# A head's gated merge split over two steps of the next head, and its store moved one step

**Trace summary.** The page is one execution under the profiler, slowest core; times in us unless marked ns, Lnnn a source line. Parts: engine busy times, 40 slices in busy tenths (PEclk is TensorE's granted clock), DMA queues, the critical chain, the costliest instruction groups (busy, mean ns, idle before and its releaser), DMA issues.

```text
span 1376.0 us, 25382 instructions
## 1 busy us (share of the span) xinstructions
PE 1264.2 (92%) x9168; PEld 1101.7 (80%) x9168; DVE 992.5 (72%) x1497; ACT 741.3 (54%) x1323; POOL 121.3 (9%) x83
## 2 busy tenths in 40 slices
PE   5778989999999999999999987999399999999966
PEld 4778989999999999999999875877278887888832
DVE  4624457587585875758757667799879998999948
ACT  2344333455454544545445455323359898999835
POOL 0522200000000000000000000000011111111042
PEclk9799999999999999999999998999679999999988
DMA  9797445234342343423334334363378999555776
GB/s 319 232 322 238 132 127 110 63 90 121 97 133 57 95 118 94 132 65 98 110 93 130 109 112 121 126 215 141 119 266 272 338 329 367 184 210 179 274 257 199
DMA packets 220326, 233.63 MB, mean 170 GB/s; under 512 B 26390, under 2 KB 193114, under 8 KB 220091
## 3 DMA queue, kind: packets, MB, share of 16 engines
q1 hardware_dynamic: 204971, 177.55, 42.1%
q0 software_dynamic: 6976, 25.23, 5.5%
q10 hardware_dynamic: 8280, 29.51, 5.4%
HBM read 177.20 MB, written 46.82 MB: 163 GB/s over the span
## 4 chain that ended last, share of the span: by engine, by line
PE 71%; DVE 13%; ACT 4%; DMA 4%; SPq 3%; issue 3%; POOL 1%; ACTq 0%; DVEq 0%; POOLq 0%
PE AB L1075 11%; PE AB L1076 10%; PE AB L1079 10%; PE S L964 6%; PE S L966 6%; PE S L965 6%; PE S L1178 4%; ACT F L1580 3%; PE T L1204 2%; PE OB L964 2%; ACT R L1580 1%; DMA F<-in_b_ada 1%; PE OB L965 1%; PE OB L966 1%; DMA F<-in_w_e_up 1%
## 5 line engine op out<-in xcount | busy, mean ns | idle before, releaser
L1075 PE MATMUL AB<-R 128*128 128x344 f32 x960 | 313.9, 331 | 1.2 <-ACT F L1580 1.2
L1076 PE MATMUL AB<-R 128*128 128x344 f32 x960 | 304.7, 321 | 0.0
L1580 ACT ACTIVATE R<-F 128x1024 fp32r<-128x1024 f32 (+3 forms) x290 | 282.4, 1024 | 31.3 <-ACT F L1580 15.8
L964 PE MATMUL S<-R 128*128 128x512 f32 x480 | 192.5, 401 | 3.2 <-ACT F L1580 1.6
L966 PE MATMUL S<-R 128*128 128x512 f32 x480 | 188.1, 392 | 0.0
L965 PE MATMUL S<-R 128*128 128x512 f32 x480 | 187.9, 391 | 0.0
L1075 PEld LDWEIGHTS AB<-R 128*128 128x128 f32 x960 | 182.0, 190 | 3.1 <-issue 3.0
L1076 PEld LDWEIGHTS AB<-R 128*128 128x128 f32 x960 | 182.4, 190 | 0.0
L1079 PE MATMUL AB<-R 128*128 128x344 f32 x960 | 171.6, 321 | 0.0
L1580 ACT ACTIVATE F<-AB 128x344 f32<-128x344 f32 (+3 forms) x129 | 59.0, 460 | 200.6 <-PE AB L1079 185.0
L1079 PEld LDWEIGHTS AB<-R 128*128 128x128 f32 x960 | 155.7, 188 | 0.0
(11 more groups left out here) (307 smaller groups left out, 2171.4 us busy)
## 6 DMA issues: line engine op xcount, KB each, us to landing
F<-in_w_ada SPq DMA_DIRECT2D x24, 1024.0 KB
F<-in_w_in SPq DMA_DIRECT2D x44, 512.0 KB, 4.7
F<-in_w_e_gate SPq DMA_DIRECT2D x16, 1024.0 KB
F<-in_w_e_up SPq DMA_DIRECT2D x16, 1024.0 KB
F<-in_w_e_down SPq DMA_DIRECT2D x16, 1024.0 KB
y_d<-F ACTq DMA_DIRECT2D x32, 512.0 KB
out<-F SPq DMA_DIRECT2D x24, 512.0 KB, 4.0
F<-F SPq DMA_DIRECT2D x192, 43.0 KB, 1.9
```

What stands on the lines that cost most here:

```text
L964: mm(out, w[0], m[1], start=start, stop=False)
L1075: mm(bank[:, 0:PIECE], whl[b][0][:, k, :], x[1][:, k, :], start=(k == 0), stop=False)
L1076: mm(bank[:, 0:PIECE], whl[b][0][:, k, :], x[0][:, k, :], start=False, stop=False)
L1580: return nc.scalar.activation(out, in_, func, **kw)
```

**Old kernel.**

- time, median of 3 runs: 1377.2 us (1373.54 to 1377.58)
- the profiled execution: time, span: 1377.86 us, 1376.0 us
- TensorE matmul busy: 1264.2 us, 92%
- TensorE weight load busy: 1101.7 us, 80%
- VectorE busy: 992.5 us, 72%
- ScalarE busy: 741.3 us, 54%
- mean DMA rate: 170 GB/s
- share of the chain that ended last: TensorE 71%, VectorE 13%, ScalarE 4%, DMA 4%

**Reference program.**

```python
def head_rmsnorm(o, g):
    of = o.astype(jnp.float32)
    y = of * lax.rsqrt(jnp.mean(jnp.square(of), axis=-1, keepdims=True) + SUBLN_EPS) * g.astype(jnp.float32)
    return y.astype(o.dtype)
...
    q, k, v, u, gates = jnp.split(
        proj, [QK_WIDTH, 2 * QK_WIDTH, 2 * QK_WIDTH + ATTN_WIDTH, 2 * QK_WIDTH + ATTN_WIDTH + POOL_WIDTH], axis=-1)
...
    o = attend(q, k, v, lam)
    attn_out = (head_rmsnorm(o, subln_g) * (1.0 - lam_init)).reshape(bt, s, ATTN_WIDTH)
    pool_out, new_pool = pool_mixer(pool_buf, u, start_pos, w_pool, pool_scale)
    g_pool, g_attn = jnp.split(jax.nn.sigmoid(gates), N_BRANCHES, axis=-1)
    merged = g_pool * pool_out + g_attn * attn_out
    x = layer_norm(alpha * x + (1 + g1) * (merged @ w_out), ln1_g, ln1_b)
```

**Patch.** The merge of a head becomes two parts. `merge_gate` stays in step 3 of the next head and forms (gate + 1) times `O32`, but writes the product into the gate's place instead of `O32`. `merge_sum` has the other two operations and stands in step 4, behind `weights(h, 2)` and ahead of `page_scores(h)`. ScalarE's copy of the next outputs into `O32` waits for `o32_read`, set by `merge_gate`, instead of `merged`. SyncE issues the store of the merged rows at the head of step 5 instead of in step 4. Behind the last head the order of operations is the same as before.

```diff
--- before.py
+++ after.py
@@ -409,6 +409,7 @@
     sq_done, ms_ready, ln_done, rst_done = ev("sq_done", 1), ev("ms_ready", 3), ev("ln_done", 3), ev("rst_done", 1)
     gate0_used = ev("gate0_used", 3)
     merged = ev("merged", 1)
+    o32_read = ev("o32_read", 1)
 
     k_landed, v_landed = sem("kpages_landed"), sem("vpages_landed")
     poolc_landed = sem("poolc_landed")
@@ -837,9 +838,9 @@
                             first_w_out()
                     if i == 3 and h < H - 1:
                         queries_stored(h + 1)
-                    if i == 4 and h:
-                        merged_stored(h - 1)
                     if i == 5:
+                        if h:
+                            merged_stored(h - 1)
                         if h < H - 1:
                             queries_everywhere(h + 1)
                         if h:
@@ -1735,7 +1736,7 @@
         def outputs(h, p):
             pv_done.wait(act, h, (p + 1) * (p + 2) // 2 - 1)
             if p == 0 and h:
-                merged.wait(act, h - 1, 0)
+                o32_read.wait(act, h - 1, 0)
             act_(O32[:, 256 * p:256 * p + 256], OB[:, 0:256]).then_inc(o_copied.sem, 1)
 
         def squares(h):
@@ -2381,17 +2382,20 @@
             cols = slice(k * PIECE, (k + 1) * PIECE)
             STT(out=poolc[:, cols], in0=gate0[turn % 2] if h < H - 1 else q32[:, cols], scalar=1.0, in1=poolc[:, cols], op0=ALU.add, op1=ALU.mult).then_inc(gate0_used.sem, 1)
 
-        def merge(h):
+        def merge_gate(h):
             copied(dve, 9 + 15 * h + (5 if h == H - 1 else 14))
             osT_copied.wait(dve, h, 0)
             sq_done.wait(dve, h, 0)
-            V(STT(out=O32, in0=gate1 if h < H - 1 else k32, scalar=1.0, in1=O32, op0=ALU.add, op1=ALU.mult))
-            if h == H - 1:
-                tables3()
+            gated = gate1 if h < H - 1 else k32
+            STT(out=gated, in0=gated, scalar=1.0, in1=O32, op0=ALU.add, op1=ALU.mult).then_inc(o32_read.sem, 1)
+
+        def merge_sum(h):
+            gated = gate1 if h < H - 1 else k32
+            o32_read.wait(dve, h, 0)
             rst_done.wait(dve, h, 0)
-            V(STT(out=O32, in0=sqr, scalar=sublng, in1=O32, op0=ALU.mult, op1=ALU.mult))
+            V(STT(out=gated, in0=sqr, scalar=sublng, in1=gated, op0=ALU.mult, op1=ALU.mult))
             gate0_used.wait(dve, h, 2)
-            TT(poolc, poolc, O32, ALU.add).then_inc(merged.sem, 1)
+            TT(poolc, poolc, gated, ALU.add).then_inc(merged.sem, 1)
 
         def tables3():
 
@@ -2473,11 +2477,13 @@
                     combine(h, i)
                     ropes(h, 2)
                     if h:
-                        merge(h - 1)
+                        merge_gate(h - 1)
                 if i == 4:
                     weights(h, 1)
                     combine(h, i)
                     weights(h, 2)
+                    if h:
+                        merge_sum(h - 1)
                     page_scores(h)
                     if h == H - 1:
                         w_out_lo(0)
@@ -2512,7 +2518,9 @@
             if n < 8:
                 w_out_lo(n)
         merged_lo(2)
-        merge(H - 1)
+        merge_gate(H - 1)
+        tables3()
+        merge_sum(H - 1)
         for n in range(3):
             last_lo(n)
```

**Effect.** The kernel needs nearly the same time, 0.31% more.

| | before | after |
|---|---|---|
| time, median (range), 13 runs each | 1376.06 us (1370.99 to 1379.48) | 1381.85 us (1378.15 to 1383.84) |
| span of the profiled execution | 1376.0 us | 1380.0 us |
| TensorE matmul busy | 1264.2 us | 1267.4 us |
| share of the chain that ended last: TensorE, VectorE | 71%, 13% | 67%, 15% |

After against before the ratio is 1.0031, 95% interval 1.0020 to 1.0042: 4.3 us slower, between 2.8 and 5.8 us. The medians in the table stand 5.8 us apart, at the upper edge of that interval. As many instructions run as before (25382 in both). What moved is who TensorE waits for.

What follows compares the result with a forecast made beforehand. The prediction took TensorE to bound the loop over heads. It summed 8 us of waits at the page transposes plus 2 us for the late store minus 1 us from the last head to 9 us slower, 1386 us, range 1378 to 1393 us.

Steps and rivals of the forecast that it cites:

- The moved work makes a wait at the page transposes: Step 4, middle heads: scores ready at 490.0 us leave TensorE waiting about 1.3 us, in six heads about 8 us.
- The slack: Head shown: VectorE finished the page scores at 487.5 us, TensorE began transposing them at 488.65 us; slack 1.2 us.
- the scores would come the full 2.5 us later: Step 4: page scores come 2.5 us later, as the second low part ahead hangs on transposes TensorE makes in its own order.
- The store and the pool load land too late for the first pool product: After the sum: late pool rows may hold VectorE up to 1.5 us; 0.3 us a head reaches TensorE, 2 us in all.
- 5.1 and 5.9 us for the two transfers: Store and load after the sum, at the longest seen; next pool rows land between 496 and 498 us.
- The last head gives back 1 us of its 1.79 us: Last head, wait before its second value product: perhaps 1 us of 1.79 us returned, since its scores are late too.
- The other side: Step 4 comes forward 2.5 us, no middle-head wait, last head gains: ends at 1373 us; chance of faster 0.06.

**Why the prediction was right in direction and twice too large.**

The change takes two VectorE operations of a head's merge, the product with the norm's scale and the addition to the pool rows (together the sum, 2.5 us), out of step 3 of the next head and puts them into step 4, behind the second low part (the last of VectorE's work on the transposed weights in that step) and ahead of the sample tokens' page scores. The main cause of the measured outcome is one new wait of TensorE: the page scores now end after TensorE is ready to transpose them (the page transposes). TensorE, which ran without a pause there, waits 0.79 us in each of heads 1 to 6, and the head grows from 85.42 to 86.27 us: 6 x 0.85 = 5.1 us. With only the 1.23 us addition left at that place the wait was gone, the head was back at 85.42 us and the time at 1377.52 us beside 1377.09 of the kernel before. With the sum put back to step 3 in those six heads alone, the time was 1375.62 us.

The forecast of 9 us was added up from 8 us for this wait, 2 us for a late store and 1 us given back by the last head. The first two terms were too large. Point by point:

- *The moved work makes a wait at the page transposes, 1.3 us a head, 8 us in all.* Right as a mechanism, too large: 0.85 us a head, 5.1 us in all. The slack was sized rightly: scores ready at 487.5, transposes at 488.65 us, 1.2 us. The step that failed is that the scores would come the full 2.5 us later, because the second low part ahead of them hangs on transposes that TensorE makes in its own order. In the kernel before it did not hang on them. VectorE's maxima, the end of its combination and the second low part, then TensorE's transposes for that low part and the last product of the next scores, head 3 before:

```profile
479.14 1.48 DVE L2312 TENSOR_REDUCE sm<-S 128x2 f32<-128x1280 f32 x1
...
483.33 0.88 DVE L2326 SCALAR_TENSOR_TENSOR F<-F,sm 128x640 f32<-128x640 f32 x1
484.14 0.55 DVE L2331 TENSOR_TENSOR R<-T,R 128x384 fp32r<-128x384 f32 x1
```

```profile
482.42 0.49 PE L1204 MATMUL T<-cst,F 128*128 128x128 f32 x3
...
488.52 0.29 PE L1181 MATMUL S<-maskb,identb 128*128 128x128 bf16 x2
```

The low part began 1.72 us after the start of those transposes (484.14 - 482.42) and directly behind VectorE's own combination. VectorE was the late one, since the merge in step 3 ran until 479.2 us while the scores of step 4 had been ready at about 477.6. With the change the same transposes began at 485.74 us:

```profile
485.74 0.49 PE L1205 MATMUL T<-cst,F 128*128 128x128 f32 x3
```

VectorE now idles 1.05 us ahead of the maxima and 0.96 us ahead of the low part, where it waits for ScalarE's copy, and the low part begins 1.31 us after the transposes (487.05 - 485.74). So 0.4 us of the delay was regained, because step 4 itself runs earlier once the sum has left step 3: 2.5 - 0.4 = 2.1 us of delay, less 1.2 us of slack, leaves 0.9 us, and a wait of 0.79 us is what the profile shows. The row of the low part, next to the end of the combination, would have told it.

- *The store and the pool load land too late for the first pool product, 2 us in all.* Wrong: 0. The forecast took 5.1 and 5.9 us for the two transfers from a head in which a weight load of 512 KB was issued between them (at 479.69 us); in another head of that trace the pool load took 6.6 us, so 5.9 us was not the longest. With the change they took 2.9 and 3.7 us in the same head; the load was issued at 493.05 us and landed near 496.8, and the product that needs it began at 499.10 us. VectorE has no wait for a DMA in the loop. With the addition alone moved the store was 6.2 us late as well, and the head was as short as before.

The weight load before, then the pool load after:

```profile
479.69 0.38 SPq L680 DMA_DIRECT2D F<-in_w_in  x1
```

```profile
493.05 0.32 SPq L851 DMA_DIRECT2D F<-pool_d  x1
```

- *The last head gives back 1 us of its 1.79 us.* Right: about 1 us. It shows best between the kernel before and the run with the sum moved in the last head alone, as these two traces have the same clock (0.72, then 1.00) while TensorE works on this stretch. From an earlier value product to the scores of step 6 head 7 took 34.48 us before and 33.46 us there:

```profile
791.30 0.39 PE L964 MATMUL OB<-R 128*128 128x256 f32 x1 [1.51 <-DVE R L2331]
...
825.78 2.02 PE L1178 MATMUL S<-R 64*128 64x512 f32 x12 [3.86 <-ACT F L1580]
```

```profile
790.08 0.39 PE L965 MATMUL OB<-R 128*128 128x256 f32 x1 [1.50 <-DVE R L2332]
...
823.54 2.61 PE L1179 MATMUL S<-R 64*128 64x512 f32 x12 [4.19 <-ACT F L1581]
```

The wait of 1.79 us ahead of the second value product went, 0.53 us came at the page transposes, and the wait for ScalarE's exponentials ahead of the scores of step 6 grew from 3.86 to 4.19 us. At the last transposes of the head 0.8 us are left of it, but there the clocks differ (1.00 before, 0.79 there, over the last 8 us), and a difference of this size is not clear of the clock: the kernel with the store moved alone, which stood at 34.47 us at the same scores, was 1.7 us behind the kernel before at those last transposes. The run's time, 1375.62 us beside 1377.09, is not clear of noise either (ratio 0.9982 to 1.0008).

- *The other side: all of step 4 comes forward by 2.5 us and no wait appears.* The maxima came forward by 1.5 us against the scores (from 1.8 to 0.3 us after the scores' last product had begun), but the low part by 0.4 us only, since it then waited for ScalarE: not enough.

The corrected sum is 5.1 + 0 - 0.8 = 4.3 us, or 4.1 us with 1.0 us for the last head, and the measured ratio says 4.3 us (2.8 to 5.8). That the first of these meets it to the tenth is luck; the interval is 3 us wide.

The two spans differ by 4.0 us, and that near agreement is partly luck, too. The traces stand 1.6 us apart already in head 0 (the same scores begin at 285.31 and 286.93 us), ahead of all work that the change moves; what made that difference is not shown. Head 7, in turn, took 1.5 us less in the profiled execution of after for a reason that is not the change; the last section shows it. The sum of the parts, 1.6 + 5.1 - 0.8 - 1.5 = 4.4 us, is the distance at the last of the transposes compared (851.88 and 856.26 us).

**What to carry to other kernels.**

In this kernel TensorE ran without a pause, and work moved on VectorE cost nothing up to the slack of its next consumer (1.23 us moved: no wait) and what exceeded it beyond (2.5 us moved: 0.85 us a head). So look for the first consumer behind the new place and read its slack, and not the engine's busy share. Then take off the delay what the move gives back upstream: the step that loses the work runs sooner until its next true wait (here 0.4 us at the low part). Here the choice between moving 2.5 us and 1.2 us was the choice between 4 us lost and no loss that could be measured. The one head where the old place really held TensorE up could have been treated alone; that variant took 1375.62 us beside 1377.09, a gain that is not clear of noise.

**What the runs showed of the hardware.**

The same wait of TensorE was followed by a lower clock in one execution and not in another. In head 7 a value product (791.30 us before, 798.02 us after) waits 1.51 us for VectorE, before and after alike, with the clock at its full level (2.4 GHz) up to there. The windows of core 0 around it (us, busy time of each engine with instructions, then the granted clock, DMA share and GB/s), first before:

```profile
779.00:791.00 12.00, 9.86 (x75) 8.76 (x72) 6.39 (x12) 6.00 (x16) 0.00 (x0) 1.00 0.71 221
791.00:797.00 6.00, 5.70 (x31) 5.19 (x32) 1.90 (x5) 3.07 (x7) 0.00 (x0) 0.72 0.61 117
797.00:807.00 10.00, 9.23 (x58) 7.83 (x57) 6.12 (x12) 5.36 (x10) 0.00 (x0) 1.00 0.17 52
```

Then after:

```profile
785.70:797.70 12.00, 9.88 (x75) 8.77 (x73) 6.38 (x12) 6.00 (x16) 0.00 (x0) 1.00 0.71 218
798.00:804.00 6.00, 5.98 (x42) 5.66 (x43) 2.30 (x7) 3.07 (x7) 0.00 (x0) 1.00 0.53 110
804.00:812.00 8.00, 7.33 (x44) 5.91 (x43) 5.29 (x9) 5.17 (x10) 0.00 (x0) 1.00 0.19 66
```

Behind the wait the granted clock is 0.72 over 6 us before, a mix of the full and the half level (1.2 GHz), and 1.00 after; TensorE issued 31 matmuls in the one and 42 in the other. From that product to the first scores of step 4 it is 15.6 us before (791.30 to 806.90) and 14.1 us after (798.02 to 812.09): 1.5 us between two executions.

The change is not the reason. With the sum moved in the last head alone, head 7 runs the same program as after, and the same stretch again had 0.72 and took 15.6 us (790.08 to 805.67), which is why the kernel before is compared with that run for the last head. With the sum left in step 3 and only the gate's product in its new place it had 1.00 and took 14.1 us (793.69 to 807.77):

```profile
793.50:799.50 6.00, 5.81 (x41) 5.49 (x42) 2.30 (x7) 3.07 (x7) 0.00 (x0) 1.00 0.55 111
```

The Trainium skill, page TensorE: Matmul & The Clock Gate, section What's actually happening, calls the number of cold matmuls run-variable for one and the same kernel. It says so of a kernel's start; these windows show the like in the middle of one.
